# First pass of a hybrid decoder layer in another order of loads, weight slices and tiles

### What is the reference?

```python
def trunk_layer(x, p, c0, n0, m0, buf_k, buf_v):
    x = x + 0.5 * swiglu(rms_norm(x, p['ffn1_norm']), w_gate1, w_up1, w_down1)   # D_FF 2816 = 22 slices of 128
    h = rms_norm(x, p['mix_norm'])
    proj = h @ p['w_in']
    ...   # mLSTM heads (chunks of 128 rows) and sliding-window attention heads, side by side
    x = x + concat(y_m, y_a) @ p['w_out']
    x = x + 0.5 * swiglu(rms_norm(x, p['ffn2_norm']), w_gate2, w_up2, w_down2)
    return x, new_state
```

### What was edited?

Seven edits, of which the first five concern the first pass. (1) The identity is loaded ahead of the first rows, the gain after them. (2) The first weight slices wait for other row loads (`AFTER`): unit 1 for rows 1, unit 2 for rows 3. (3) In the first pass the weight slices 4 and 5 of the second group are loaded ahead of the first group's down weights. (4) The first group takes its tiles in another order: tile 0 for all four slices, then tiles 1 and 2 for slices 0 and 1, then for slices 2 and 3. (5) The first two pieces of `w_in` are issued once `u` of slice 3, tile 1 is done. (6) A slice's activations go to buffer `j % 6` instead of its place in the group, in all passes, so that slices 4 and 5 do not reuse buffers of slices 0 to 3. (7) Planned landings change (`LANDS0`, rows 12 to 21, mixer rows 2, 3, 8 and 9), and in the last pass the down products of the last group get rank 9 instead of 8.

```diff
-LANDS0 = [5.0, 11.0, 14.0, 18.0, 21.0, 24.0, 28.0, 31.0]
+LANDS0 = [7.0, 11.0, 13.0, 16.0, 19.0, 22.0, 26.0, 30.0]
...
-    nt, first = len(tiles(p)), FIRST if p else 4
+    nt, first = len(tiles(p)), FIRST
...
-        if gi == 0:
+        if gi == 0 and p:
             gu = [(gi, j, t) for t in range(nt) for j in js[0:first]] + gu[first * nt:]
+        elif gi == 0:
+            gu = [(gi, j, 0) for j in js] + [(gi, j, t) for pair in (js[0:2], js[2:4]) for t in (1, 2) for j in pair]
...
             out += [('wgu', p, j, gi) for j in js] + [('wd', p, gi, k) for k in range(len(js) // 2)]
+        if p == 0:
+            out = out[0:4] + out[6:8] + out[4:6] + out[8:]
     return out
...
-AFTER = {2: 2, 3: 4, 4: 7, 5: 7}
+def aslot(j):
+
+    return j % 6
+
+
+AFTER = {1: 1, 2: 3, 3: 4, 4: 7, 5: 7}
...
-                    q >= XFIRST and ('SP', ('mst', q - 11)), XFIRST <= q < XLAST and ('SP', ('xcp', 9)), q in (16, 17) and ('SP', ('ml', 7)), lands=8.0 if XFIRST <= q < XLAST else 14.0)
+                    q >= XFIRST and ('SP', ('mst', q - 11)), XFIRST <= q < XLAST and ('SP', ('xcp', 9)), q in (16, 17) and ('SP', ('ml', 7)), lands=8.0 if XFIRST <= q < XLAST else 19.0 if 12 <= q < XFIRST else 14.0)
...
-            pg = (p, gi - 1) if gi else (p - 1, 3)
...
+                pg = (p, [i for i, o in enumerate(GROUPS) if j - 6 in o][0]) if j >= 6 else (p - 1, 3)
...
-                        *[('POOL', ('wd', p, gi, k)) for k in range(len(js) // 2)], rank=8 if gi == 3 else 9, reader='DVE')
+                        *[('POOL', ('wd', p, gi, k)) for k in range(len(js) // 2)], rank=8 if gi == 3 and p < END else 9, reader='DVE')
...
-        m(mq(c), 'ml', 1.3 if full else 0.1, ('SP', ('xst', *place(c))), c >= 2 and c < FULL + 2 and dve('hn', c - 2), *last_u, c >= FULL + 3 and ('SP', ('mst', c - 3)), c > FULL and dve('hn', c - 1), behind, lands=12.0 if full else 15.0)
+        m(mq(c), 'ml', 1.3 if full else 0.1, ('SP', ('xst', *place(c))), c >= 2 and c < FULL + 2 and dve('hn', c - 2), *last_u, c >= FULL + 3 and ('SP', ('mst', c - 3)), c > FULL and dve('hn', c - 1), behind, lands=12.0 if full else 19.0 if c in (2, 3, 8, 9) else 15.0)
...
-    put('DVE', ('start',), 13.0)
+    put('DVE', ('start',), 5.0)
+    put('SP', ('ident',), 0.1)
...
-        put('SP', ('stage', k), 0.1, *((('SP', ('cols',)), ('SP', ('xl', 7))) if k < 2 else (('ACT', ('fold', k - 2)),)), lands=16.0)
+        put('SP', ('stage', k), 0.1, *((('SP', ('cols',)), ('PE', ('u', 0, 3, 1, 0))) if k < 2 else (('ACT', ('fold', k - 2)),)), lands=16.0)
...
-                if k >= 2:
-                    passed.wait_ge(*act.at('fold', k - 2))
+                passed.wait_ge(*(act.at('fold', k - 2) if k >= 2 else pe.at('u', 0, 3, 1)))
...
-        def start():
-            e.dma_start(out=gain[:, :], in_=n1_d.to_broadcast([128, D])).then_inc(d_gain.sem, 16)
-            e.dma_start(out=identf[:, :], in_=ident_d).then_inc(d_const.sem, 16)
...
-            if k == 'start':
-                start()
+            if k == 'ident':
+                e.dma_start(out=identf[:, :], in_=ident_d).then_inc(d_const.sem, 16)
+            elif k == 'start':
+                e.dma_start(out=gain[:, :], in_=n1_d.to_broadcast([128, D])).then_inc(d_gain.sem, 16)
...
-                        m = e.matmul(ps[0:nt, :], actv[:, jl, i * 128:i * 128 + nt], wd(p, gi, jl)[:, half * 512:(half + 1) * 512], start=jl == 0, stop=jl == nj - 1)
+                        m = e.matmul(ps[0:nt, :], actv[:, aslot(GROUPS[gi][jl]), i * 128:i * 128 + nt], wd(p, gi, jl)[:, half * 512:(half + 1) * 512], start=jl == 0, stop=jl == nj - 1)
...
-                tt(actv[:, jl, t0:t0 + w], sg[:, s2, 0:w], ps[:, 0:w], ALU.mult).then_inc(*dve.up('mul', p, j, t_))
+                tt(actv[:, aslot(j), t0:t0 + w], sg[:, s2, 0:w], ps[:, 0:w], ALU.mult).then_inc(*dve.up('mul', p, j, t_))
```

More of the change, by code:

```diff
@@ L1025, in _ @@
                         for s_ in range(4):
-                            m = e.matmul(ps[32 * s_:32 * s_ + nt, 0:256], actv[:, jl, i * 128:i * 128 + nt], wd(p, gi, jl)[:, s_ * 256:(s_ + 1) * 256], start=jl == 0, stop=jl == nj - 1)
+                            m = e.matmul(ps[32 * s_:32 * s_ + nt, 0:256], actv[:, aslot(GROUPS[gi][jl]), i * 128:i * 128 + nt], wd(p, gi, jl)[:, s_ * 256:(s_ + 1) * 256], start=jl == 0, stop=jl == nj - 1)
                     else:
-                        m = e.matmul(ps[0:nt, :], actv[:, jl, i * 128:i * 128 + nt], wd(p, gi, jl)[:, half * 512:(half + 1) * 512], start=jl == 0, stop=jl == nj - 1)
+                        m = e.matmul(ps[0:nt, :], actv[:, aslot(GROUPS[gi][jl]), i * 128:i * 128 + nt], wd(p, gi, jl)[:, half * 512:(half + 1) * 512], start=jl == 0, stop=jl == nj - 1)
                 m.then_inc(*pe.up('dn', p, gi, i, half))
@@ L1664, in _ @@
                 t0, w = tiles(p)[t_]
-                jl = j - GROUPS[gi][0]
                 if silu(p, gi):
```

### Where does the old version spend its time?

How to read it: one execution, slowest core, us unless ns; L and a number is a source line. 1 busy time by engine, 2 the same in 40 slices (tenths; PEclk the granted TensorE clock), 3 DMA queues, 4 the chain that set the end, 5 groups by cost and what they waited for, 6 DMA issues and landing times.

```text
span 1848.1 us, 38745 instructions; the slowest of 8 cores (1826.8 to 1848.1 us)
## 1 busy us (share of the span) xinstructions
PE 1757.7 (95%) x12735; PEld 1056.7 (57%) x12882; DVE 1178.5 (64%) x3054; ACT 1021.8 (55%) x2350; POOL 172.6 (9%) x270
## 2 busy tenths in 40 slices
PE   4999997999899999999999999999999999999998
PEld 3556554544344556665566666666755666665554
DVE  4442346888785577676487766577665776765444
ACT  5631136552334766765576767666756767564333
POOL 1001000000000100011100101100101001001110
PEclk9999998999999999999999999999999999999999
DMA  9965475455667844555744626833657455376554
GB/s 227 215 152 89 72 172 138 95 104 102 127 126 206 220 89 104 115 126 115 186 78 92 131 56 128 202 59 104 115 104 186 78 137 107 81 176 128 90 93 117
DMA packets 90604, 232.98 MB, mean 126 GB/s; under 512 B 8660, under 2 KB 30472, under 8 KB 89192
## 3 DMA queue, kind: packets, MB, share of 16 engines
q0 software_dynamic: 48048, 137.56, 41.8%
q1 hardware_dynamic: 42360, 92.93, 15.1%
HBM read 313.41 MB, written 45.65 MB: 194 GB/s over the span
## 4 chain that ended last, share of the span: by engine, by line
PE 82%; DMA 6%; DVE 5%; ACT 4%; issue 3%; DVEq 0%; ACTq 0%; SPq 0%; POOL 0%; POOLq 0%
PE ps L1028 20%; PE ps L1007 19%; PE ps L1014 18%; PE ps L976 10%; PE ps L1207 4%; PE ps L982 2%; DMA sb_xr<-xin 2%; DMA sb_wout<-cV 1%; DMA sC<-sb_wout 1%; PE ps L1181 1%; DVE sb_sg L1629 1%; DVE sb_actb L1629 1%; PE ps L1046 1%; DMA y<-sb_xr 1%; DVE sb_wout L1629 1%
## 5 line engine op out<-in xcount | busy, mean ns | idle before, releaser
L1007 PE MATMUL ps<-sb_hT,sb_ring 128*128 128x320 bf16 (+5 forms) x2629 | 472.2, 322 | 15.5 <-DVE sb_sg L1629 7.2
L1014 PE MATMUL ps<-sb_hT,sb_ring 128*128 128x320 bf16 (+5 forms) x2633 | 468.6, 321 | 6.6 <-DVE sb_wout L1629 3.7
L1028 PE MATMUL ps<-sb_ring,sb_actb 128*128 128x512 bf16 x1831 | 420.4, 379 | 12.6 <-DVE sb_actb L1629 7.1
L1007 PEld LDWEIGHTS ps<-sb_hT,sb_ring 128*128 128x128 bf16 x2640 | 253.5, 98 | 168.4 <-issue 25.2
L1014 PEld LDWEIGHTS ps<-sb_hT,sb_ring 128*128 128x128 bf16 x2640 | 253.7, 98 | 154.7 <-issue 11.4
L1362 ACT ACTIVATE sb_sg<-ps 128x320 f32<-128x320 f32 (+5 forms) x276 | 132.6, 480 | 337.9 <-PE ps L1007 274.5
L1028 PEld LDWEIGHTS ps<-sb_ring,sb_actb 128*128 128x128 bf16 x1892 | 179.4, 98 | 209.0 <-issue 13.1
L1684 DVE SCALAR_TENSOR_TENSOR sb_xr<-ps,sb_xr 128x512 f32<-128x512 f32 x344 | 232.6, 687 | 92.5 <-PE ps L1028 90.5
L1629 DVE TENSOR_TENSOR sb_actb<-sb_sg,ps 128x320 bf16<-128x320 f32 (+4 forms) x330 | 176.6, 536 | 127.3 <-PE ps L1014 94.5
L1629 DVE TENSOR_TENSOR sb_sg<-sb_sg,ps 128x320 f32<-128x320 f32 (+5 forms) x276 | 148.6, 539 | 158.2 <-ACT sb_sg L1366 146.9
L976 PE MATMUL ps<-sb_win,sb_mix 128*128 128x512 bf16 (+1 forms) x969 | 211.5, 361 | 4.7 <-ACT sb_scal L1544 1.0
(11 more groups left out here) (280 smaller groups left out, 1928.6 us busy)
## 6 DMA issues: line engine op xcount, KB each, us to landing
sb_ring<-wgu POOLq DMA_DIRECT2D x110, 512.0 KB, 7.2
sb_ring<-wd POOLq DMA_DIRECT2D x55, 512.0 KB, 7.8
sb_ring<-wgux POOLq DMA_DIRECT2D x44, 512.0 KB, 5.6
y<-sb_xr SPq DMA_DIRECT2D x43, 512.0 KB, 4.8
sb_mix<-win SPq DMA_DIRECT2D x8, 1426.0 KB, 15.0
sb_xr<-xin SPq DMA_DIRECT2D x22, 512.0 KB, 16.7
sb_ring<-wdx POOLq DMA_DIRECT2D x22, 512.0 KB, 6.1
x<-sb_xm SPq DMA_DIRECT2D x14, 512.0 KB, 2.9
```

The costliest lines, as they stand in the source:

```text
L1007: m = e.matmul(ps[:, 0:w], wgu(p, j)[:, 0, dc, :], hTv(p)[:, dc, t0:t0 + w], start=dc == 0, stop=dc == 7)
L1014: m = e.matmul(ps[:, 0:w], wgu(p, j)[:, 1, dc, :], hTv(p)[:, dc, t0:t0 + w], start=dc == 0, stop=dc == 7)
L1028: m = e.matmul(ps[0:nt, :], actv[:, jl, i * 128:i * 128 + nt], wd(p, gi, jl)[:, half * 512:(half + 1) * 512], start=jl == 0, stop=jl == nj ...
```

### What were the times without the change?

| what | value |
|---|---|
| times of three runs | 1849.65, 1851.59, 1956.86 us |
| the profiled execution's own time | 1849.68 us |
| span of its slowest core (core 2) | 1848.1 us |
| spans of the eight cores | 1826.8 to 1848.1 us |
| TensorE (PE) busy | 1757.7 us (95%) |
| VectorE (DVE) busy | 1178.5 us (64%) |
| ScalarE (ACT) busy | 1021.8 us (55%) |
| mean DMA traffic | 126 GB/s |
| granted TensorE clock, mean of core 2 | 0.992 |

### What did the forecast say?

TensorE was taken to bound the kernel, busy for 1757.7 us. Gains of 3 + 4 + 3 + 2.5 = 12.5 us, with perhaps 2 us lost, gave 1851.6 - 10.5 = 1841 us, range 1831 to 1851 us.

### Did it help?

The edit saved 1.1% of the run time.

The changed kernel took 1830.11 and 1830.36 us where both dies ran undisturbed, against 1849.65 and 1851.59 us before: ratio 0.989, 95% interval [0.9847, 0.9932], or 20 us less.

What follows compares the result with a forecast made beforehand.

Steps and rivals of the forecast that it cites:

- all three places: Where TensorE stands for roughly 90 us and part can be won back: the start, the turn and the end.
- the turn from the first to the second pass: Between 300 and 320 us, TensorE idle 7.5 us; planning 19 us lets mixer work go ahead of the chain: 3 us back.
- the end: Last down products: the first block, taken last, fills TensorE's 2.62 us wait for the last activation: 2.5 us.
- The start: First pass: rows come about 3 us sooner; the 3.35 us wait and slow matmuls behind it go, 4 us.
- slices awaited closer to their use: Weight slices two to four are awaited closer to their use: perhaps 2 us lost.
- the forecast's three terms: First pass: rows 3 us sooner, 4 us from the 3.35 us wait and slow matmuls, perhaps 2 us lost on slices.
- The wait of 3.35 us on TensorE: At 57.08 us, said to come of ScalarE standing at a w_in piece; should go, with slow matmuls behind: 4 us.
- holding back the transfers of `w_in` brings rows sooner: First pass: w_in held until late in the first group, with the second slice held: rows about 3 us sooner.
- The strongest way to the other side: Recomputed engine orders bring 17 us of new waits, at the turn or sample group's work: 1858 us; no separate chance given.

### Why was the prediction wrong?

The forecast was 1841 us, 10.5 us less than before, in a range from 1831 to 1851 us; the kernel took 1830.2 us, 20 us less, just below that range. The direction was right in all three places. One term was too small by more than three times, and two were somewhat too small.

**The main cause, and the step that failed, is the turn from the first to the second pass, put at 3 us.** The planned landing of a load is the time that the planner in Python assumes from issue to arrival when it fixes each engine's order. Only raising it from 14 to 19 us for rows 12 to 21, in the kernel before, took 14 us off (1838.3 against 1852.5 us, ratio 0.9918 [0.9894, 0.9942]). With the mixer rows' landings raised as well, as the change has it, it was 10.6 us in five executions (1841.8 against 1852.4 us), while four more took 1863 to 1868 us for a reason that is not known. Added to the kernel with the new first pass, the raised landings and the end together took off 15.6 us (1845.8 to 1830.2 us; 14 us by the ratios of 0.9965 and 0.989 to the kernel before), of which the end is 3 to 4 us. So in the changed kernel the landings are worth 10 to 12 us, not 3.

The forecast read one hole of one core (7.5 us idle between 300 and 320 us, on core 2), said that mixer work would go ahead of the late row but that the bytes would arrive no sooner, and concluded that little could be won back. Its premises held: the loads were issued in the same order and took about as long, and other work did go ahead. The size was wrong, for three reasons:

- The hole was not the price of the bytes but of the order. ScalarE stood 4.50 us at a row, and the normalization of the sample rows, which did not need it, stood behind it; TensorE waited 3.24 us for the row and then 4.07 us for the sample rows. With the rows' landings raised that normalization ran at 280.68 instead of 302.17 us and TensorE had neither wait. Further on, VectorE waited 6.8 us for the sample group's state on core 2, which cost TensorE 3.7 us at 477 us; this wait was gone as well, on all cores, though no run shows by which path.
- A hole can be paid twice, since the clock may fall behind it: between 474 and 484 us core 2 was busy for 6.28 us at a granted clock of 0.66. The Trainium skill (TensorE: Matmul & The Clock Gate, What's actually happening) describes two levels, 2.4 GHz when the array is busy and 1.2 GHz after idling. The trace agrees: eight matmuls of 512 columns took 3.57 us behind this hole and 1.89 us elsewhere:

```profile
477.67 3.57 PE L1014 MATMUL ps<-sb_hT,sb_ring 128*128 128x512 bf16 x8 [3.70 <-DVE sb_wout L1629]
485.48 1.89 PE L1007 MATMUL ps<-sb_hT,sb_ring 128*128 128x512 bf16 x8
```

- The metric is the slowest of eight cores, and the cores differed. In 24 executions of the kernel before, in 86 of 96 pairs (cores 0 and 1, 2 and 3, and so on) one core ended over 10 us later than the other, in no pair were both above 1845 us, and which of the two lost changed from one execution to the next; the slower one ended at 1848.0 us in the mean and the faster one at 1832.9 us. With the rows' landings raised these were 1835.0 and 1832.2 us: 13 us off the slower core, under 1 us off the faster one. In the changed kernel they were 1827.8 and 1824.5 us. In the profile before, the four slow cores are those on which ScalarE waited longest for rows: 4.0 to 7.7 us, against 0.2 to 1.9 us on the four others.

Why one core of a pair gets its rows later is not shown by any run here. The Trainium skill (HBM Reference, Specifications (TRN2)) says that the two cores of a pair share the bandwidth of one memory domain, which would fit; it was not tested with one core of a pair alone. What is shown is that a plan with 5 us more patience for these rows hardly feels it.

**The start, put at 3 + 4 us less 2 us for slices awaited closer to their use, was about right in sum and partly wrong in its reasons.** With only the first pass changed the kernel took 6.6 us less (1845.8 against 1852.4 us), where the forecast's three terms make 5 us, and the first pass ended about 6 us sooner. The first gate product began 4.2 us sooner (25.5 to 21.3 us, mean of eight cores), of which 2.5 us came from loading the identity first: with it third it began at 23.8 us. The waits for slices were there, 1.44 and 0.67 us on core 7. The wait of 3.35 us on TensorE went, as forecast, but the forecast misread it as ScalarE standing at a piece of `w_in`. ScalarE stood at nothing: it was casting two landed pieces, for 5.22 us. That holding back the transfers of `w_in` brings rows sooner did not show either: issued at 20 us again, in the same order of the engines, they left the end of the first group at 53.8 to 57.9 us, against 53.6 to 58.2 us. How much of the rest comes from holding the second slice, and how much from the new order of tiles, was not tried.

**The end, put at 2.5 us, had the right mechanism and lacked the clock.** With the last down products taken last and nothing else changed, the kernel took 3 to 4 us less (ratio 0.9983 [0.9973, 0.9993]). On four cores the 36 matmuls behind the wait of 2.40 us took 9.45 to 9.62 us instead of the 7.85 us that they take at full clock, and on these the end was worth up to 4.1 us; on the four others they took 7.71 to 7.93 us, and it was worth the wait alone.

The parts add up: 6.6 + 10.6 + 3.8 = 21.0 us, against 20 us measured; the 10.6 us are those of the five faster executions. The strongest way to the other side, new waits of 17 us from the new order, appeared in the forecast's size only in the four executions just named, which are not explained. Otherwise it appeared in small: the raised landings of the mixer rows cost about 3.5 us, and the shortest time of any core for passes two and three rose from 603.2 to 608.3 us with both kinds raised. Whether the changed kernel would be faster without the mixer rows' landings was not run.

### What carries over to other kernels?

Where a plan made ahead fixes the order of in-order engines, a load that comes later than planned holds up all the work placed behind it, also work that does not need it. Read the planned times against the slowest core's transfers, and ask what stands behind each awaited load. More patience is not free: for the rows it won 14 us here, for the mixer rows it cost about 3.5 us, so try each kind of load alone. Price a wait of TensorE with what the clock may lose behind it. And when the metric is the slowest core, compare the cores' spans first: here, a difference between them that changed places from run to run was time that a more patient order could win.

### What did the runs show that was not expected?

- In 86 of 96 pairs of neighbouring cores, under the same program, one was over 10 us slower, about 1848 against 1833 us in the mean, changing places between executions; raising the planned landing of ten row loads brought all eight cores within 5.6 us.
- A load of 64 KB landed at 3.2 us when it was issued first and at 11.4 us when it was issued third, behind two of 512 KB.
- The same wait of 2.40 us was followed by matmuls at a lowered clock on four cores, which cost 1.6 to 1.8 us more, and by matmuls at full clock on the four others.
